# The product of one-hot picks and key indices goes from VectorE to GpSimd, its sums one head later

**Profiler page.** One profiled execution on the slowest core, in us unless ns is written; L12 is line 12 of the kernel. 1 busy time (PEld: TensorE's weight loads), 2 busy tenths in 40 slices (PEclk: granted clock), 3 DMA queues, 4 the chain that ended last, 5 costly groups with the idle time before them and its releaser, 6 DMA issues.

```text
span 2289.9 us, 42492 instructions
## 1 busy us (share of the span) xinstructions
PE 2189.0 (96%) x15428; PEld 1958.5 (86%) x15428; DVE 1484.2 (65%) x2798; ACT 1024.3 (45%) x1737; POOL 21.5 (1%) x32
## 2 busy tenths in 40 slices
PE   9999999899999998999898879989999999999999
PEld 7998997799889976899887647879888999999998
DVE  5556996555645555655574556988887666666665
ACT  4335775443434345533452344326734444444443
POOL 0000000000000000000000000000000000000000
PEclk9999999999999999999999999999999999999999
DMA  6554653455475534455430014433477676665554
GB/s 214 184 189 158 217 170 120 144 186 184 154 282 179 194 116 130 148 186 190 150 109 31 15 41 139 147 129 137 155 236 236 206 224 203 206 188 186 188 183 138
DMA packets 107551, 377.28 MB, mean 165 GB/s; under 512 B 11761, under 2 KB 17665, under 8 KB 107073
## 3 DMA queue, kind: packets, MB, share of 16 engines
q1 hardware_dynamic: 102848, 354.88, 47.1%
q0 software_dynamic: 4608, 21.15, 2.9%
HBM read 362.29 MB, written 13.69 MB: 164 GB/s over the span
## 4 chain that ended last, share of the span: by engine, by line
PE 83%; DVE 8%; ACT 3%; DVEq 2%; DMA 1%; issue 1%; ACTq 1%; SPq 0%
PE bank L341 68%; PE bank L367 4%; PE bank L1524 3%; PE bank L2410 3%; DMA ring<-in_w 1%; DVE arena L2553 1%; DVE arena L2546 1%; ACTq L463 1%; ACT w_hi L293 1%; DVE arena L2547 1%; PE bank L564 1%; DVE arena L2574 0%; DVE arena L2571 0%; DVE w_lo L298 0%; DVE arena L2576 0%
## 5 line engine op out<-in xcount | busy, mean ns | idle before, releaser
L298 DVE TENSOR_TENSOR w_lo<-ring,w_hi 128x1024 fp32r<-128x1024 f32 x581 | 702.6, 1222 | 421.9 <-ACT w_hi L293 419.8
L293 ACT ACTIVATE w_hi<-ring 128x1024 fp32r<-128x1024 f32 x581 | 605.6, 1056 | 633.1 <-PE bank L341 552.5
L341 PE MATMUL bank<-u_hi,w_hi 128*128 128x256 f32 x2568 | 731.1, 285 | 7.1 <-DVE w_lo L298 7.1
L341 PE MATMUL bank<-u_lo,w_hi 128*128 128x256 f32 x2568 | 728.9, 284 | 0.0
L341 PE MATMUL bank<-u_hi,w_lo 128*128 128x256 f32 x2568 | 728.9, 284 | 0.0
L341 PEld LDWEIGHTS bank<-u_hi,w_hi 128*128 128x128 f32 x2568 | 494.3, 192 | 18.4 <-DVE w_lo L298 7.6
L341 PEld LDWEIGHTS bank<-u_lo,w_hi 128*128 128x128 f32 x2568 | 494.3, 192 | 7.3 <-issue 0.5
L341 PEld LDWEIGHTS bank<-u_hi,w_lo 128*128 128x128 f32 x2568 | 494.3, 192 | 0.0
L341 PE MATMUL bank<-w_hi,x_hi 128*128 128x512 f32 x992 | 392.8, 396 | 9.7 <-DVE x_lo L1030 4.0
L341 PE MATMUL bank<-w_lo,x_hi 128*128 128x512 f32 x992 | 391.0, 394 | 0.0
L341 PE MATMUL bank<-w_hi,x_lo 128*128 128x512 f32 x992 | 388.7, 392 | 0.0
(11 more groups left out here) (310 smaller groups left out, 1773.6 us busy)
## 6 DMA issues: line engine op xcount, KB each, us to landing
ring<-in_w SPq DMA_DIRECT2D x264, 512.0 KB, 3.7
ring<-in_expert_u SPq DMA_DIRECT2D x128, 512.0 KB, 3.5
ring<-in_expert_v SPq DMA_DIRECT2D x128, 512.0 KB, 4.2
ring<-in_ssm_in SPq DMA_DIRECT2D x40, 512.0 KB, 4.5
gate_dram<-con SPq DMA_DIRECT2D x16, 576.0 KB, 2.8
arena<-gate_dram POOLq DMA_DIRECT2D x9, 1024.0 KB, 8.7
ring<-in_ssm_out SPq DMA_DIRECT2D x16, 512.0 KB, 3.7
ring<-in_w_o SPq DMA_DIRECT2D x16, 512.0 KB, 4.1
```

The lines of the kernel that those rows point to most:

```text
L293: act.activation(w_hi[slot][:, :], ring[slot][:, :], ACT.Copy).then_inc(hi_made[slot], 1)
L298: dve.tensor_tensor(w_lo[slot][:, :], ring[slot][:, :], w_hi[slot][:, :].bitcast(F32), ALU.subtract).then_inc(freed[slot], 1)
L341: mm = pe.matmul(out, left[a], right[b], start=start and n == 0, stop=stop and n == 2, skip_group_check=True)
```

**Old kernel.**

- time, median of 3 runs: 2285.85 us (2284.62 to 2289.81)
- the profiled execution: its time, its span: 2291.66 us, 2289.9 us
- TensorE matmul (PE) busy: 2189.0 us, 96% of the span
- VectorE (DVE) busy: 1484.2 us, 65%
- ScalarE (ACT) busy: 1024.3 us, 45%
- GpSimd (POOL) busy: 21.5 us, 1%
- mean granted TensorE clock: 0.984 of full speed

**Computes.**

```python
PEER_HEADS = 8
N_KEYS = 128
PEER_TOPK = 16
...
def peer_ffn(h, w_pq, sub_keys, expert_u, expert_v):
    ...
        q = (hb @ w_pq).reshape(TOK_BLOCK, PEER_HEADS, 2, PEER_DHALF)
        s = jnp.einsum('thpd,hpnd->thpn', q, sub_keys).astype(jnp.float32)
        s1, i1 = lax.top_k(s[:, :, 0], PEER_TOPK)
        s2, i2 = lax.top_k(s[:, :, 1], PEER_TOPK)
        cand_s = (s1[..., :, None] + s2[..., None, :]).reshape(TOK_BLOCK, PEER_HEADS, PEER_TOPK * PEER_TOPK)
        cand_i = (i1[..., :, None] * N_KEYS + i2[..., None, :]).reshape(TOK_BLOCK, PEER_HEADS, PEER_TOPK * PEER_TOPK)
        top_s, pos = lax.top_k(cand_s, PEER_TOPK)
        idx = jnp.take_along_axis(cand_i, pos, axis=-1)
        gate = jax.nn.softmax(top_s, axis=-1).astype(hb.dtype)
        u = expert_u[idx]
        act = jax.nn.gelu(jnp.einsum('thkd,td->thk', u, hb), approximate=False)
        vv = expert_v[idx]
        return jnp.einsum('thk,thkd->td', gate * act, vv)
```

**Change tried.** The product `pick * top_f` goes to GpSimd, which waits for the comparison (`picks_found`) and reports back (`picks_weighed`). What followed the product on VectorE (the sums, the reciprocal and the normalisation of the gates) becomes `finish(i)` and runs one head later, behind the sum of the candidates; before VectorE overwrites `top_f` it waits for the product of the head before. So VectorE does only the maxima, the searches and the replacements of `top16` while GpSimd may be at the product. The last head's `finish` comes after the loop. Some drains between VectorE's instructions go as well. Apart from that, one semaphore of another stage (`bias_stored`) is merged into `line_moved`.

```diff
--- before.py
+++ after.py
@@ -1121,7 +1121,7 @@
             pool.dma_start(bias_all[:, :, :], line_dram.unsqueeze(0).broadcast_to([P, 16, 384])).then_inc(S("line_moved"), 16)
             pool.wait_ge(S("line_moved"), 32)
 
-            pool.dma_start(bias_dram.rearrange("h (p y) -> p h y", p=P), bias_all[:, :, :]).then_inc(S("bias_stored"), 16)
+            pool.dma_start(bias_dram.rearrange("h (p y) -> p h y", p=P), bias_all[:, :, :]).then_inc(S("line_moved"), 16)
 
         def kv_tensor(pe):
             pe.wait_ge(S("kv_made"), 4)
@@ -1183,7 +1183,7 @@
         Q, SC, PT, OUT = bank[0:2], bank[2:4], bank[4:6], bank[6]
 
         def attn_sync(sp):
-            sp.wait_ge(S("bias_stored"), 16)
+            sp.wait_ge(S("line_moved"), 48)
             sp.wait_ge(S("h_updated"), 4 * upd["attn"] + 1)
             def query(b, i):
                 load(sp, b, io["w_q"][bass.ds(2 * i + b, 1), :, :], "attn", i)
@@ -2523,6 +2523,10 @@
             step(1, bodies_b - 1, ahead=False, more=False)
 
         def peer_pool(pool):
+            for i in range(PH):
+                pool.wait_ge(S("picks_found"), i + 1)
+                pool.tensor_tensor(pick, pick, top_f.unsqueeze(2).broadcast_to([P, 2 * TT, TOPK, TOPK]),
+                                   ALU.mult).then_inc(S("picks_weighed"), 1)
             for s in range(2):
                 pool.wait_ge(S(f"gates_stored{s}"), 16 * (NCHUNKS // 2) + 16)
             for g in range(AWAY // GROUP):
@@ -2553,13 +2557,26 @@
                     dve.max_index(as_int(indices)[:, r, 8:16], values[:, r, 8:16], less[:, r, :])
                 dve.drain()
 
+            def finish(i):
+                of_head = slice(TOPK * i, TOPK * (i + 1))
+                dve.wait_ge(S("gate_exp"), i + 1)
+                dve.reduce_sum(gate_sum[:, 0, :], gate, AX.X)
+                dve.drain()
+                dve.reciprocal(gate_sum[:, 1, :], gate_sum[:, 0, :])
+                dve.reduce_sum(choice.rearrange("p n t k -> p (n t) k")[:, 0:2 * TT, of_head], pick, AX.X)
+                dve.drain()
+                dve.tensor_tensor(choice[:, 2, :, of_head], gate, spread(gate_sum[:, 1, :], TOPK), ALU.mult)
+
             for i in range(PH):
-                of_head = slice(TOPK * i, TOPK * (i + 1))
                 dve.wait_ge(S("score_out"), i + 2)
                 top16(top, top_i, score, score2, range(4))
+                if i:
+                    dve.wait_ge(S("picks_weighed"), i)
                 dve.tensor_copy(flat(top_f), as_int(flat(top_i)))
                 dve.tensor_tensor(cand.rearrange("p t (a b) -> p t a b", a=TOPK), top[:, 0:TT, :].unsqueeze(3).broadcast_to([P, TT, TOPK, TOPK]),
                                   top[:, TT:2 * TT, :].unsqueeze(2).broadcast_to([P, TT, TOPK, TOPK]), ALU.add)
+                if i:
+                    finish(i - 1)
                 dve.drain()
                 top16(best, best_i, cand, cand2, range(TT))
                 dve.tensor_tensor(gate, best, best[:, :, 0:1].broadcast_to([P, TT, TOPK]), ALU.subtract).then_inc(S("best_ready"), 1)
@@ -2569,19 +2586,11 @@
                 dve.tensor_copy(best_abf, as_int(best_ab))
                 dve.drain()
                 dve.tensor_tensor(pick.rearrange("p r k a -> p (r k) a"), spread(best_abf, TOPK),
-                                  C("iota", 0, TOPK).unsqueeze(1).broadcast_to([P, 2 * TT * TOPK, TOPK]), ALU.is_equal)
-                dve.drain()
-                dve.tensor_tensor(pick, pick, top_f.unsqueeze(2).broadcast_to([P, 2 * TT, TOPK, TOPK]), ALU.mult)
-                dve.drain()
-                dve.reduce_sum(choice.rearrange("p n t k -> p (n t) k")[:, 0:2 * TT, of_head], pick, AX.X)
-                dve.drain()
-                dve.wait_ge(S("gate_exp"), i + 1)
-                dve.reduce_sum(gate_sum[:, 0, :], gate, AX.X)
-                dve.drain()
-                dve.reciprocal(gate_sum[:, 1, :], gate_sum[:, 0, :])
-                dve.drain()
-                dve.tensor_tensor(choice[:, 2, :, of_head], gate, spread(gate_sum[:, 1, :], TOPK), ALU.mult)
-                dve.drain()
+                                  C("iota", 0, TOPK).unsqueeze(1).broadcast_to([P, 2 * TT * TOPK, TOPK]),
+                                  ALU.is_equal).then_inc(S("picks_found"), 1)
+            dve.wait_ge(S("picks_weighed"), PH)
+            finish(PH - 1)
+            dve.drain()
             dve.sem_inc(S("choice_ready"), 1)
             dve.wait_ge(S("choice_turned"), 1)
             for k in range(3):
```

**Estimate beforehand.** The prediction took VectorE's chain to bound the routing stage, with TensorE idle 7.95 us. It expected 5.7 to 7.6 us back, perhaps up to 1 us more from faster matmuls, and forecast 2279.0 us, range 2276.0 to 2283.2.

**After the run.** The edit hardly moved the run time (-0.37%).

The changed kernel takes 2280.34 us (median of 8 runs, 2276.51 to 2282.53), the kernel before 2288.98 us in the same sessions (median of 8 runs, 2284.62 to 2293.83). The ratio is 0.9963 with a 95% interval of 0.9949 to 0.9976: faster by 0.24 to 0.51%, or 5.5 to 11.7 us. In the profiled execution the span is 2280.4 us, 9.5 us less than before.

The account below looks back on a forecast made before the run.

Parts of the forecast that it names:

- What bounds the stage, and the most that can come back: Routing stage, eight heads: VectorE's chain ends last; TensorE's idle 7.95 us before the last head's choice is the most recoverable.
- TensorE takes over the pace: Routing stage: VectorE falls from 16 to some 14.35 us a head, less than TensorE's 14.7 us, so TensorE sets the pace.
- One exposed product at the end: Last head: one GpSimd product, 1.23 us at VectorE's price to about 3.1 us, stays exposed; gain 5.7 to 7.6 us.
- The other products hide: Earlier heads: GpSimd's products hide under some 5.2 us of VectorE's maxima.
- Up to 1 us more from a faster clock after the shorter wait: After TensorE's idle time: 32 matmuls took 8.35 us against 7.3 us at the earlier pace; up to 1 us may return.
- The way to slower, a GpSimd product of 8 us: Routing stage: VectorE would wait 3 us in each head, the choice come 18 us later, 2304 us in all; slower 0.05.
- The total: Whole kernel: 2279.0 us, range 2276.0 to 2283.2; chance 0.76 of faster by over 0.2%, 0.19 within 0.2%.

**Why the prediction was right, and where a step missed.**

The main cause is that over the eight heads of the routing stage VectorE's chain became shorter than TensorE's. Before, VectorE's last comparison came 112.4 us after its first (1427.8 to 1540.2 us), 16.05 us a head, while TensorE needs 14.7 us a head, so TensorE ran dry and waited 7.95 us for the last head's choice (the key indices and gates that it transposes). After the change a head costs VectorE 14.37 us when it does not wait, as the comparisons on either side of such a head show:

```profile
1500.46 1.23 DVE L2588 TENSOR_TENSOR arena<-arena,con 128x1024 f32<-128x1024 f32 x1
...
1514.83 1.22 DVE L2588 TENSOR_TENSOR arena<-arena,con 128x1024 f32<-128x1024 f32 x1
```

In most heads it now waits about 0.45 us for the scores, and TensorE's wait for the choice is 2.08 us. From the first scores to the transposes of the choice the kernel takes 123.72 us in place of 130.17; the rest of the program, 734 us, is unchanged, so these microseconds come off the end. With the product put back on VectorE and everything else left as changed, the stretch was 128.06 us: of the 6.45 us, 4.34 hang on where the product runs, and 2.11 on the later sums and the dropped drains, which were not tried apart.

Step by step:

- **What bounds the stage, and the most that can come back (TensorE's idle 7.95 us).** It held. The wait shrank by 5.9 us, and the gain of 6.45 us at the transposes stays under that limit. It is no limit for the stretch behind the wait, though: with only the last head's product back on VectorE 9.41 us were saved up to the first gate products, 7.52 of them up to the transposes and the rest behind them, where the work ran at the higher clock (1.0 in place of 0.5).
- **TensorE takes over the pace.** It held: scores every 14.7 us before and after, and VectorE waits for them. VectorE's own 14.37 us a head met a forecast of 14.35. The forecast had the last comparison end 119.1 us after the first scores; it ended after 119.4 us.
- **One exposed product at the end, 1.2 to 3.1 us.** It held. The product took 2.36 us, the two handovers 0.08 and 0.04 us, and the sums behind it 1.80 us. The forecast of 5.7 to 7.6 us at the transposes met 6.45. The Trainium skill (GPSIMD Engine Reference, Elementwise — side-by-side cycle accounting) gave 2.25 us by estimate; the trace agrees within 5%.
- **The other products hide.** It held: VectorE waits for GpSimd once, 2.46 us, in the last head. With the sums taken in the same head it waited 2.47 us where its own product had cost it 1.23 us and a drain, each head took 16.87 us (the products start that far apart), and the stretch was 7.2 us longer than before.
- **Up to 1 us more from a faster clock after the shorter wait.** This step missed in size: little came of it. The 32 matmuls behind the transposes took 8.16 us in place of 8.35, a return of 0.19 us. The wait of 2.08 us was still followed by half the clock, as these windows of TensorE in the changed kernel show (from and to in us, length, busy time, granted clock, share and GB/s of the DMA; 0.5 is 1.2 GHz, 1.0 is 2.4):

```profile
1535.00:1537.00 2.00, 1.54 (x7) 0.64 0.58 229
1537.00:1539.00 2.00, 2.00 (x6) 0.51 0.04 8
1539.00:1541.00 2.00, 2.00 (x11) 1.00 0.00 0
```

  The microsecond was there to be had with a still shorter wait: with only the last head's product made by VectorE the wait was 0.94 us, the clock stayed at 1.0, and the same 32 matmuls took 7.07 us.
- **The way to slower, a GpSimd product of 8 us.** It did not come: the product took 2.36 us. Its price of 18 us was put too high; seven heads longer by 1.3 us each and 6.8 us more at the end come to about 16.
- **The total.** The gain forecast against the kernel before was 6.9 us. The measured one is 8.6 us between the medians, with an interval of 5.5 to 11.7. What the trace puts down to the stage is 6.66 us, inside that interval; the 2 us between the two are less than the times resolve. That the total came within 1.3 us of the forecast 2279.0 says little: the 2285.85 us from which the forecast started lie 3.1 us under the later median of the kernel before, so scatter of that size is in the figure. The profiled executions differ by 2.9 us ahead of the stage, where kernels with the same instructions spread over 6.7 us. The merged semaphore, the change's other part, in an earlier stage, was not tried alone. The kernel with the product back on VectorE has it too, and took 0.8 us less than the kernel before (interval 0 to 5.9 us), where its trace gives 1.3 us at the gate products; so no gain from the semaphore shows, but one of a few us is not excluded.

**What to carry to other kernels.**

Handing an operation to a slower engine can pay when its result is not needed at once. The product took 2.36 us on GpSimd against 1.23 on VectorE, and it won 6.5 us where its consumer came a head later, but lost 7.2 us where the consumer waited. (The 6.5 us include what the later sums and dropped drains bring by themselves, 2.1 us with the product on VectorE.) Look for what bounds next before counting the relief: with TensorE at 14.7 us a head the stage could not follow VectorE all the way down. And look at the last turn of the loop, where nothing hides the slower engine; made by VectorE there, the product let TensorE start 1.1 us earlier and kept its clock in the trace, though the times of the whole kernel are too coarse to show it.

**What the runs showed of the hardware that was not expected.**

**Two-operand work and GpSimd.** The prediction did not reckon with this; a run was made to look for it. A comparison of two operands on VectorE, 1.23 us alone, took 2.81 us when it was issued 0.6 us after the start of GpSimd's product, and the product kept its 2.35 us. In the one head of that run in which the product was already over, the added comparison took 1.21 us. With such a comparison added in seven heads the stretch was 137.57 us in place of 123.72, the comparisons' own time included. The Trainium skill (SBUF — State Buffer, Who interferes with whom) says: "A DVE instruction with two SBUF inputs contends with a GpSimd instruction that reads SBUF". The trace agrees: 1.6 us of delay, about the 1.7 us that the product still had to run. In the changed kernel VectorE does only maxima, searches and replacements beside the product; a two-operand instruction of this size in their midst would have cost such a delay. How much of the 6.5 us hangs on that order was not measured apart.

**A longer wait is not a dearer one.** The 32 matmuls behind TensorE's wait for the choice took 7.07 us after 0.94 us of waiting, 8.16 after 2.08, 9.19 after 6.32, 8.19 after 7.89, 8.35 after 7.95 and 7.88 after 8.15 (one trace each). In the kernel before, the clock fell near 1541.9 (0.72 of full speed between 1541 and 1543), some 3 us before TensorE started again, so that part of the slow time cost nothing; these are its windows around the restart at 1544.83:

```profile
1541.00:1543.00 2.00, 0.00 (x0) 0.72 0.00 0
1543.00:1545.00 2.00, 0.17 (x1) 0.50 0.00 0
1545.00:1547.00 2.00, 2.00 (x8) 0.50 0.03 8
1547.00:1549.00 2.00, 2.00 (x7) 0.57 0.00 0
```

With the product put back on VectorE and everything else as changed, the case of 9.19 us, it fell only about 1.2 us before the restart at 1539.56, and more of the slow time fell on work:

```profile
1537.00:1539.00 2.00, 0.00 (x0) 0.84 0.00 0
1539.00:1541.00 2.00, 1.44 (x7) 0.50 0.00 0
1541.00:1543.00 2.00, 2.00 (x6) 0.50 0.04 8
1543.00:1545.00 2.00, 2.00 (x6) 0.50 0.00 0
1545.00:1547.00 2.00, 2.00 (x10) 0.96 0.00 0
```
